# Last halved gathers of a PEER layer: each issue made to wait for an earlier landing

## The chip, the cores and the metric

The kernel runs on all 8 NeuronCores of one Trainium2 chip. Each core computes 32 of the 256 tokens from its own copies of the inputs; nothing is exchanged. A time is the device time of the slowest core in microseconds (us).

## The reference, cut to what matters

The kernel computes one decoder layer. The first part (adaLN modulation, a combined input projection, eight MLA heads and eight block-sparse heads, an output projection) is untouched and ends some 115 us before the end. The part around the change is the channel sub-layer, PEER retrieval over 16,384 single-neuron experts:

```
def peer_ffn(h, w_pq, sub_keys, u_tab, v_tab):
    ...
    best, pos = lax.top_k(cand, K)                      # K = 16 of 256 candidates, 8 heads
    expert = jnp.take_along_axis(cand_idx, pos, axis=-1)
    gate = jax.nn.softmax(best, axis=-1)
    ...
        a = jnp.einsum('btd,bthkd->bthk', hb, u_tab[eb])   # dot of h with each chosen u row
        a = jax.nn.gelu(a, approximate=False) * gb
        return jnp.einsum('bthk,bthkd->btd', a, v_tab[eb]) # weighted sum of the v rows
...
x = x + gt_f * peer_ffn(...)
return rmsnorm(x, g_final)
```

A token has 8 heads of 16 experts, so 128 rows of u and of v, 1,024 floats each. A core reads 32 x 128 x 8 KB = 33.6 MB of table rows.

## The kernel before, in words

**Picks.** The 128 partitions hold 32 tokens x 4 groups of two heads, and each partition has 32 *picks* (`SLOTS`). One pick is one row of `uv_tab` for every partition; u and v of an expert lie side by side there, so a row is 8 KB and a pick 1 MB. Picks go in 8 batches of 4 (`BATCH`).

**Gathers.** GpSimd (POOL) issues them as indirect DMAs, which run on DMA queue q0. Picks 0 to 27 (`WHOLE`) are fetched whole, one DMA each (L412). The last batch, picks 28 to 31, is fetched in halves (L421): first the four u halves (table 0), then the four v halves (table 1), 0.5 MB each. In this text they are u0 to u3 and v0 to v3. Issues are made in the order of the program.

**Ring.** The destination `G` has 10 slots of 8 KB per partition. Pick p reuses the slot of pick p - 10, so its issue waits on `s_vdone`, which TensorE raises after the v products of each pick. `half_place` puts u0 to u3 in the slots of picks 18 and 19, and v0 to v3 in those of picks 20 and 21, two halves to a slot.

**Landings.** Each whole gather raises `s_gather[slot]` by 16 (picks 26 and 27 have slots 6 and 7), each half its own `s_half[table][r]`.

**Consumers.** VectorE (DVE) waits for each pick's landing and takes the dot of its u part with h (L857, 1.2 us a pick). After four dots ScalarE applies GELU (L552), DVE multiplies by the gate (L860) and spreads the weights into `WSEL` (L863). TensorE (PE) then adds up the v parts, eight matmul records a pick (L1171). In the last batch PE waits for each v half by itself, and runs twelve matmul records with no use of their result ahead of it (L1165). Behind v3 come a product with a gate, the last residual and norm (L869 to L875) and the store of the output by SyncE (SP, L391).

**What else uses the DMA engines.** SP's weight loads run on queue q1 from the start; its last issue is at 131 us, and they have landed by 158 us. From there to the final store the gathers of q0 are alone, apart from small instruction fetches.

Of the kernel before, what the change touches and what calls it, by code (L numbers as in the profile page):

```python
# [103 lines left out]
BATCH = 4  # L104
BATCHES = SLOTS // BATCH
GATHER_RING = 10
WHOLE = SLOTS - BATCH
# [16 lines left out]
def half_place(table, pick):  # L124


    behind, half = divmod(table * BATCH + pick - WHOLE, 2)
    return (WHOLE + behind) % GATHER_RING, half, WHOLE + behind - GATHER_RING


def build(nc, const, bias, xT, w_ada, w_ckv, w_mk, w_q, w_mv, w_uq, w_ukv, w_out,
# [147 lines left out]
    with ExitStack() as ctx:  # L279
        PS = ctx.enter_context(nc.psum_tensor("PS", [P, 8, 512], F32))  # L280

        def sem(name):
            return ctx.enter_context(nc.semaphore(name))
# [8 lines left out]
        s_gather = [sem(f"s_gather{i}") for i in range(GATHER_RING)]  # L292
        s_half = [[sem(f"s_half{t}{i}") for i in range(BATCH)] for t in range(2)]
# [100 lines left out]
        @block.gpsimd  # L394
        def _(pool):
            nc.gpsimd.memset(ONES[:], 1.0).then_inc(s_ones, 1)
            nc.gpsimd.memset(QM[:], 0.0).then_inc(s_zeroq, 1)
            for k in range(TOPK):
                ins = nc.gpsimd.memset(IOTA[:, k:k + 1], float(k))
            ins.then_inc(s_iota, 1)  # L400

            pool.wait_ge(s_zq, 1)
            nc.gpsimd.memset(QN[:], 0.0).then_inc(s_zeron, 1)  # L403


            for pick in range(WHOLE):
                if pick % TOP == 0:
                    pool.wait_ge(s_pick, pick // TOP + 1)
                if pick >= GATHER_RING:
                    pool.wait_ge(s_vdone, pick - GATHER_RING + 1)  # L410
                slot = pick % GATHER_RING
                pool.indirect_dma_start(G[:, slot, :], None, uv_tab,  # L412
                                        bass.IndirectOffsetOnAxis(ap=EXPERT[:, pick:pick + 1], axis=0),
                                        bounds_check=EXPERTS - 1).then_inc(s_gather[slot], 16)

            pool.wait_ge(s_halfrow, 1)
            for table in range(2):
                for r in range(BATCH):
                    slot, half, was = half_place(table, WHOLE + r)
                    pool.wait_ge(s_vdone, was + 1)  # L420
                    pool.indirect_dma_start(G[:, slot, half * D:(half + 1) * D], None,  # L421
                                            uv_tab.rearrange("e (two d) -> (e two) d", two=2),
                                            bass.IndirectOffsetOnAxis(ap=HALF_ROW[:, table, r:r + 1], axis=0),
                                            bounds_check=2 * EXPERTS - 1).then_inc(s_half[table][r], 16)
# [850 lines left out]
```

## Time and profile before

| | |
|---|---|
| time, median of 3 runs | 263.75 us (262.22 to 266.06) |
| the profiled execution's own time | 262.13 us |
| its span, slowest core (core 3) | 260.3 us |
| spans of the 8 cores | 258.1 to 260.3 us |
| data moved, mean rate | 83.26 MB, 320 GB/s |
| busy share: PE, DVE, ACT, POOL | 60%, 42%, 13%, 15% |
| gathers whole / halved | 28 of 1 MB / 8 of 0.5 MB |

The span runs from the first to the last instruction of a core. The difference of 1.8 us to the execution's own time lies around it. All rows below are of core 3 unless a row says another. In a list of instructions, the bracket at a row's end says how long the engine had been idle and what ended that. In a list of windows, the last three columns are the granted TensorE clock (1.0 is 2.4 GHz), the mean busy share of the 16 DMA engines, and the rate.

### The profile page before, as it was taken

The numbers are of one execution on the slowest core, as the hardware profiler recorded it, in microseconds if no ns is written. First come the engines' busy times: TensorE is split into PE (matmuls) and PEld (weight loads), VectorE is DVE, ScalarE is ACT, GpSimd is POOL, SyncE is SP. The second block draws the span as 40 slices with busy tenths as digits, with TensorE's granted clock in tenths as the row PEclk, the third lists the DMA queues.
The fourth block names the chain that finished last, engine by engine and source line by source line (L and its number), as shares of the span: only waits on it lengthen the run. The fifth ranks groups of instructions, "written<-read, shape, count | busy, mean of one in ns | idle before, by whom it ended". The sixth has DMA issues, their size and how long they took to land.

```text
span 260.3 us, 3221 instructions; the slowest of 8 cores (258.1 to 260.3 us)
## 1 busy us (share of the span) xinstructions
PE 156.9 (60%) x1331; PEld 88.2 (34%) x1331; DVE 108.9 (42%) x264; ACT 34.0 (13%) x79; POOL 38.6 (15%) x59
## 2 busy tenths in 40 slices
PE   0499459999999995399945872050413324050752
PEld 0265228778774442334523530020101102020421
DVE  0527329004022047500317998434354434344723
ACT  1504011301151204002010302000000000000020
POOL 2000000000000000000000573050606051723000
PEclk9999855999999999655995565555757555755695
DMA  6999999999999999999999999999999999999940
GB/s 150 309 326 335 346 328 360 320 340 338 330 342 325 340 334 351 334 341 351 322 355 324 350 344 330 342 320 342 341 346 334 349 344 337 339 354 316 309 176 20
DMA packets 11398, 83.26 MB, mean 320 GB/s; under 512 B 1268, under 2 KB 1524, under 8 KB 2680
## 3 DMA queue, kind: packets, MB, share of 16 engines
q1 hardware_dynamic: 6048, 49.29, 56.3%
q0 software_dynamic: 5184, 33.56, 37.9%
q10 hardware_dynamic: 152, 0.22, 0.4%
q8 instruction: 10, 0.16, 0.2%
q14 instruction: 4, 0.03, 0.0%
HBM read 82.93 MB, written 0.13 MB: 319 GB/s over the span
## 4 chain that ended last, share of the span: by engine, by line
DMA 54%; PE 30%; DVE 6%; issue 4%; POOL 2%; SPq 1%; POOLq 1%; ACT 1%; DVEq 0%
DMA G<-uv_tab,EXPERT 24%; DMA ADA<-w_ada 14%; DMA G<-uv_tab,HALF_ROW 7%; PE PS L968 5%; DMA W_C<-w_ckv 5%; DMA W_PQ<-w_pq 4%; PE PS L952 4%; PE PS L1171 4%; PE PS L899 3%; PE PS L1111 2%; PE PS L913 2%; POOL G L412 2%; DVE G L857 1%; PE PS L995 1%; PE PS L1002 1%
## 5 line engine op out<-in xcount | busy, mean ns | idle before, releaser
L1171 PE MATMUL PS<-G,WSEL 128*32 128x256 f32 x256 | 28.6, 613 | 63.8 <-DVE WSEL L863 62.6
L857 DVE CUSTOM_DVE_ANT_0 G<-G,PS 128x1024 f32<-128x1024 f32 x32 | 39.0, 1220 | 45.5 <-DMA G<-uv_tab,EXPERT 42.9
L412 POOL DMA_INDIRECT G<-uv_tab,EXPERT x28 | 28.7, 1023 | 122.3 <-DVE EXPERT L804 74.3
L1171 PEld LDWEIGHTS PS<-G,WSEL 128*32 128x32 f32 x256 | 10.4, 162 | 81.5 <-DVE WSEL L863 68.8
L899 PE MATMUL PS<-ADA,SILUR 128*32 128x256 f32 x160 | 15.4, 533 | 4.9 <-DMA ADA<-w_ada 4.9
L968 PE MATMUL PS<-XT,W_MK 128*128 128x256 f32 x64 | 14.5, 382 | 0.0
L1045 PE MATMUL PS<-W_MV,XT 128*128 128x512 f32 x32 | 14.2, 595 | 0.0
L886 PE MATMUL PS<-CONST,SELV 32*128 32x256 f32 x16 | 8.0, 619 | 10.0 <-DVE SELV L579 10.0
L552 ACT ACTIVATE GE<-DOT 128x4 f32<-128x4 f32 x8 | 1.6, 205 | 90.3 <-DVE DOT L857 90.3
L968 PEld LDWEIGHTS PS<-XT,W_MK 128*128 128x128 f32 x64 | 12.0, 190 | 2.0 <-issue 0.4
L403 POOL MEMSET QN<- 128x512 f32 x1 | 0.5, 524 | 69.0 <-PE PS L995 69.0
L952 PE MATMUL PS<-XT,W_C 128*128 128x256 f32 x32 | 10.0, 490 | 0.8 <-DMA W_C<-w_ckv 0.8
L899 PEld LDWEIGHTS PS<-ADA,SILUR 128*32 128x32 f32 x160 | 5.5, 140 | 13.4 <-DMA ADA<-w_ada 7.6
L1134 PE MATMUL PS<-W_PQ,H2T 128*32 128x128 f32 x128 | 6.0, 346 | 5.3 <-DMA W_PQ<-w_pq 5.3
L421 POOL DMA_INDIRECT G<-uv_tab,HALF_ROW x8 | 8.0, 1002 | 6.9 <-PE PS L1171 5.0
L952 PEld LDWEIGHTS PS<-XT,W_C 128*128 128x128 f32 x32 | 8.1, 256 | 2.8 <-DMA W_C<-w_ckv 1.2
L1045 PEld LDWEIGHTS PS<-W_MV,XT 128*128 128x128 f32 x32 | 6.0, 190 | 7.1 <-issue 7.0
L886 PEld LDWEIGHTS PS<-CONST,SELV 32*128 32x128 f32 x16 | 3.9, 282 | 12.1 <-DVE SELV L579 10.0
L899 PE MATMUL PS<-LATE_ADA,SILUR 128*32 128x256 f32 x64 | 5.2, 462 | 3.6 <-DMA LATE_ADA<-w_ada 3.6
L1134 PEld LDWEIGHTS PS<-W_PQ,H2T 128*32 128x32 f32 x128 | 4.4, 137 | 7.0 <-DMA W_PQ<-w_pq 5.4
L1111 PE MATMUL PS<-W_OUT,OT 128*32 128x256 f32 x64 | 6.0, 559 | 0.5 <-DVE OT L764 0.5
L747 DVE SCALAR_TENSOR_TENSOR GATED<-ADA,SILU,GATED 128x1024 f32<-128x1024 f32 x4 | 5.1, 1284 | 1.9 <-DMA ADA<-w_ada 1.9
(230 smaller groups left out, 205.4 us busy)
## 6 DMA issues: line engine op xcount, KB each, us to landing
ADA<-w_ada SPq DMA_DIRECT2D x12, 1024.0 KB, 17.0
LATE_ADA<-w_ada SPq DMA_DIRECT2D x6, 1024.0 KB, 24.0
W_Q<-w_q SPq DMA_DIRECT2D x2, 2560.0 KB, 29.9
W_OUT<-w_out SPq DMA_DIRECT2D x2, 2048.0 KB, 25.1
SPARE_ADA<-w_ada SPq DMA_DIRECT2D x4, 1024.0 KB, 31.2
W_PQ<-w_pq SPq DMA_DIRECT2D x4, 1024.0 KB, 13.9
W_UQ<-w_uq SPq DMA_DIRECT2D x1, 2304.0 KB, 42.4
EARLY_ADA<-w_ada SPq DMA_DIRECT2D x2, 1024.0 KB, 20.1
```

The lines of the kernel that those rows point to most:

```text
L412: pool.indirect_dma_start(G[:, slot, :], None, uv_tab, bass.IndirectOffsetOnAxis(ap=EXPERT[:, pick:pick + 1], axis=0), bounds_check=EXPERT ...
L421: pool.indirect_dma_start(G[:, slot, half * D:(half + 1) * D], None, uv_tab.rearrange("e (two d) -> (e two) d", two=2), bass.IndirectOffse ...
L857: V.tensor_tensor_reduce(g, g, hrep, 1.0, 0.0, ALU.mult, ALU.add, DOT[:, pick:pick + 1]).then_inc(s_dot, 1)
L886: return mm(o, SELV[r, v * Q4:(v + 1) * Q4, :].rearrange("p j t -> p (j t)"), SMALL[r, :], start=True, stop=stop)
L899: ins = mm(PS[quarter(j), ADA_BANK[v], 0:DQ], SILUR[:, k, :], ada_tile(m)[:, side * D + j * DQ:side * D + (j + 1) * DQ], start=False, stop ...
L913: ins = mm(PS[:, 2, 0:T], ONES[:], SQ[:, k, :], start=(k == 0), stop=(k == KD - 1))
L952: ins = mm(PS[:, 2, i * T:(i + 1) * T], W_C[:, k, i * P:(i + 1) * P], XT[:, k, :], start=(k == 0), stop=(k == KD - 1))
L968: ins = mm(PS[:, 4 + i // 2, i % 2 * T:(i % 2 + 1) * T], W_MK[:, i, k, :], XT[:, k, :], start=(k == 0), stop=(k == KD - 1))
L1045: ins = mm(PS[:, bank, :], XT[:, k, n * P:(n + 1) * P], W_MV[:, k, :], start=(k == 0), stop=(k == KD - 1))
L1111: ins = mm(PS[quarter(j), 5, 0:DQ], OT[:, a, quarter(q)], W_OUT[:, k, j * DQ:(j + 1) * DQ], start=(k == 0), stop=(k == KD - 1))
L1134: ins = mm(PS[quarter(s), 6, c], H2T[:, a, quarter(j)], W_PQ[:, h, k, s * P:(s + 1) * P], start=(k == 0), stop=(k == KD - 1))
L1171: ins = mm(PS[quarter(j), 4, 0:DQ], WSEL[:, b % 2, r, :], g[:, j * DQ:(j + 1) * DQ], start=(pick == 0), stop=(pick == SLOTS - 1))
```

## The change

Each of the eight halved issues gets one more wait. u0 and u1 wait until pick 26 has landed whole, u2 and u3 until pick 27 has. Each v half waits until the u half of the same pick has landed. Issue order, sizes, slots and consumers stay.

```
                 for r in range(BATCH):
                     slot, half, was = half_place(table, WHOLE + r)
                     pool.wait_ge(s_vdone, was + 1)
+                    if table == 0:
+                        last = WHOLE - BATCH // 2 + r // 2
+                        pool.wait_ge(s_gather[last % GATHER_RING], 16 * (last // GATHER_RING + 1))
+                    else:
+                        pool.wait_ge(s_half[0][r], 16)
                     pool.indirect_dma_start(G[:, slot, half * D:(half + 1) * D], None,
```

## Rows read from the trace of the kernel before

**Rows 1.** The page, chain that ended last: shares of the span, then by line.
```profile
DMA 54%; PE 30%; DVE 6%; issue 4%; POOL 2%; SPq 1%; POOLq 1%; ACT 1%; DVEq 0%
DMA G<-uv_tab,EXPERT 24%; DMA ADA<-w_ada 14%; DMA G<-uv_tab,HALF_ROW 7%; PE PS L968 5%; DMA W_C<-w_ckv 5%; DMA W_PQ<-w_pq 4%; PE PS L952 4%; PE PS L1171 4%; PE PS L899 3%; PE PS L1111 2%; PE PS L913 2%; POOL G L412 2%; DVE G L857 1%; PE PS L995 1%; PE PS L1002 1%
```

**Rows 2.** The chain in order of time: start us, us, what; its end.
```profile
233.52 0.33 issue
233.85 1.00 POOL G L421
...
236.39 17.67 DMA G<-uv_tab,HALF_ROW
...
254.10 1.12 PE PS L1171 x8
```

**Rows 3.** POOL's instructions by time: pick 26, pick 27, u0, v0, v3.
```profile
220.18 1.00 POOL L412 DMA_INDIRECT G<-uv_tab,EXPERT  x1 [7.51 <-PE PS L1171]
221.45 1.00 POOL L412 DMA_INDIRECT G<-uv_tab,EXPERT  x1 [0.27 <-issue]
222.73 1.00 POOL L421 DMA_INDIRECT G<-uv_tab,HALF_ROW  x1 [0.27 <-issue]
...
232.58 1.00 POOL L421 DMA_INDIRECT G<-uv_tab,HALF_ROW  x1 [5.03 <-PE PS L1171]
...
236.39 1.00 POOL L421 DMA_INDIRECT G<-uv_tab,HALF_ROW  x1 [0.27 <-issue]
```

**Rows 4.** DVE's instructions by time: dots of picks 26, 27, u0, u3, then WSEL.
```profile
237.62 1.22 DVE L857 CUSTOM_DVE_ANT_0 G<-G,PS 128x1024 f32<-128x1024 f32 x1 [2.03 <-DMA G<-uv_tab,EXPERT]
...
240.28 1.22 DVE L857 CUSTOM_DVE_ANT_0 G<-G,PS 128x1024 f32<-128x1024 f32 x1 [1.43 <-DMA G<-uv_tab,EXPERT]
...
242.63 1.22 DVE L857 CUSTOM_DVE_ANT_0 G<-G,PS 128x1024 f32<-128x1024 f32 x1 [0.36 <-DMA G<-uv_tab,HALF_ROW]
...
248.52 1.22 DVE L857 CUSTOM_DVE_ANT_0 G<-G,PS 128x1024 f32<-128x1024 f32 x1 [1.18 <-DMA G<-uv_tab,HALF_ROW]
...
250.22 0.29 DVE L863 TENSOR_TENSOR WSEL<-WT,SAME 128x128 f32<-128x128 f32 x1
```

**Rows 5.** PE's matmuls by time: v1, v2 and v3.
```profile
251.59 0.64 PE L1171 MATMUL PS<-G,WSEL 128*32 128x256 f32 x8 [0.38 <-DMA G<-uv_tab,HALF_ROW]
252.84 1.08 PE L1171 MATMUL PS<-G,WSEL 128*32 128x256 f32 x8 [0.61 <-DMA G<-uv_tab,HALF_ROW]
254.10 1.08 PE L1171 MATMUL PS<-G,WSEL 128*32 128x256 f32 x8 [0.19 <-DMA G<-uv_tab,HALF_ROW]
```

**Rows 6.** Windows: 5 us of whole rows, 12 us mostly of halves.
```profile
225.00:230.00 5.00, 0.00 (x0) 0.00 (x0) 2.46 (x4) 0.11 (x1) 2.01 (x3) 0.54 0.98 341
237.00:249.00 12.00, 6.43 (x44) 3.58 (x44) 7.06 (x13) 0.20 (x1) 0.39 (x1) 0.63 0.98 309
```

**Rows 7.** Windows of 1 us at the end of the gathers.
```profile
248.00:249.00 1.00, 0.76 (x4) 0.33 (x2) 0.48 (x1) 0.00 (x0) 0.00 (x0) 1.00 0.97 299
249.00:250.00 1.00, 0.00 (x0) 0.00 (x0) 0.75 (x2) 0.20 (x1) 0.00 (x0) 1.00 0.79 287
250.00:251.00 1.00, 0.43 (x8) 0.16 (x8) 0.45 (x2) 0.99 (x1) 0.00 (x0) 1.00 0.45 184
251.00:252.00 1.00, 0.62 (x12) 0.16 (x8) 0.00 (x0) 0.49 (x2) 0.00 (x0) 1.00 0.18 74
252.00:253.00 1.00, 0.39 (x10) 0.17 (x8) 0.00 (x0) 0.00 (x0) 0.00 (x0) 0.85 0.13 53
253.00:254.00 1.00, 0.92 (x8) 0.03 (x4) 0.00 (x0) 0.00 (x0) 0.00 (x0) 0.50 0.05 20
```

**Rows 8.** POOL's first gather, then queues in 145.8:149.9 and in 149.9:151.
```profile
145.82 1.15 POOL L412 DMA_INDIRECT G<-uv_tab,EXPERT  x1 [74.35 <-DVE EXPERT L804]
...
q1 hardware_dynamic: 193, 1.43, 97.7%
...
q0 software_dynamic: 26, 0.21, 65.8%
q1 hardware_dynamic: 29, 0.16, 40.8%
```

**Rows 9.** Core 2: its first gather, then queues in 146.5:149.1 and in 149.2:150.
```profile
146.56 1.15 POOL L412 DMA_INDIRECT G<-uv_tab,EXPERT  x1 [75.68 <-DVE EXPERT L804]
...
q1 hardware_dynamic: 117, 0.84, 91.7%
...
q0 software_dynamic: 7, 0.06, 44.0%
```

**Rows 10.** The output's store, issue to landing: name, issuer, KB, us.
```profile
out<-RES SPq DMA_DIRECT2D x1, 128.0 KB, 1.7
```

## The prediction, made before the changed kernel had run

> **What bounds the kernel now.** I read the chain of waits first. Over the whole span 54% of it is DMA, and the two gather groups alone hold 31% [rows 1]. At its end [rows 2] the chain goes from the issue of v3 straight through 17.67 us of transfer to the last eight matmul records at 254.10. So the end is set by when v3's data land, and anything else in this stage counts only if it moves that landing.
>
> POOL's rows come next [rows 3]. u0 is issued at 222.73, v0 at 232.58 and v3 at 236.39. DVE's rows tell when things land, since DVE starts a dot as soon as its row is there [rows 4]: pick 26 at 237.6, pick 27 at 240.3, u0 by 242.6, u3 at 248.5. All eight issues are therefore made before pick 26 has landed, 15 to 26 us ahead of use. The eight halves queue up, and the DMA engines go from one to the next without a gap.
>
> The windows say the same from the engines' side. They are 0.98 busy both in whole rows and in halves, at 341 and 309 GB/s [rows 6]. The stage is bound by the rate at which 16 busy engines move data, not by issue, DVE or PE. Then comes a feature that the averages hide [rows 7]: the rate falls from 287 to 20 GB/s between 249 and 254. The 16 engines don't end together. The missing shares of 249 to 254 add up to 0.21 + 0.55 + 0.82 + 0.87 + 0.95 = 3.4 us, so the mean engine ends 3.4 us ahead of the last one. Those last ones deliver v1, v2 and v3 about 1.25 us apart [rows 5], against 0.524 MB / 309 GB/s = 1.70 us for a half while all are at work.
>
> **What the change removes, adds and moves.** No byte and no instruction is removed. Eight waits are added on POOL, where nothing but these eight issues stands behind them, and nobody waits for POOL except through the landings. The waits bind with certainty: u0's moves from 222.73 to behind 237.6. The old waits for slots are met by 232.6 [rows 3], so they no longer matter.
>
> *Issue times.* From a release to the start of the issue POOL takes 0.34 us (0.33 of it in [rows 2]), and issues stand 1.27 us apart [rows 3]. Pick 26 lands at 237.62, so u0 is issued at 237.96 and u1 at 239.23. Pick 27 lands at 240.28: u2 at 240.62, u3 at 241.89. POOL is free for v0 at 243.16.
>
> *From issue to the first data.* The trace of before has no gather issued into an idle queue. The nearest are the first ones, beside weight loads that fill the engines. On core 3 not one q0 packet moves up to 149.9, and 26 do in the next 1.1 us: 4.1 us after the issue [rows 8]. On core 2 none moves within 2.5 us, and seven in the 0.9 us from 2.6 us on [rows 9]. Below, POOL's instruction alone takes 1.0 us [rows 3]; the output store needs 1.7 us from issue to landing on SP's queue [rows 10], so 2.7 us for both is an estimate for a small transfer. Bounds: 1.0 and 4.1 us. I take 2.9, nearer to core 2 and the store, because at 238 one transfer is left in the queues instead of a filled one.
>
> *The gap.* u0's first data then flow at 237.96 + 2.9 = 240.9. The mean engine has run out of work about 3 us ahead of pick 27's last, near 237.3. Most engines so stand idle for about 3.5 us that they worked through before. This is the cost.
>
> *The data.* 8 x 0.524 = 4.19 MB at 309 GB/s [rows 6] take 13.6 us; at the 341 of whole rows, 12.3. I take 13.6, since the packets are those of halves. Four outstanding halves cover 4 x 1.70 = 6.8 us, and from a landing to the next data it is 0.34 + 2.9 = 3.2 us, so after the restart the engines should not run dry.
>
> *The return.* While most engines idle, the late ones catch up, and all start u0 nearly together. The 3.4 us by which the mean engine led at the end [rows 7] shrink; some lead will build up again in 13 us. I take 0.5 us (bounds 0 and 3.4).
>
> *Sum.* 240.9 + 13.6 + 0.5 = 255.0 for v3, against 254.1 now: 0.9 us later. The gap of 3.5 is nearly paid by the 2.9 us of lead that end up as work. Hidden edits cost nothing: u3 would land near 248 as before, and WSEL is written 1.7 us behind u3's dot start [rows 4], well ahead of v3. The last matmuls take 1.08 us at a clock of 0.50 (1.2 GHz) and would take 0.64 at 1.00 [rows 5, 7]; at worst nothing, at best 0.4 us is gained there. The profiled time becomes 262.1 + 0.9 = 263.0 us. That execution lies 1.6 us below the median of the runs shown, 263.75; against the median I forecast **264.6 us**.
>
> *A rule against this change.* The trace shows that 17.67 us of issue-to-landing cost nothing while the queue is full, because the engines were 0.98 busy all through [rows 2, 6]. The Trainium skill, "DMA: Bandwidth & Descriptors", section "Rules for kernel authors", says to issue a DMA early and wait on its semaphore late, so that the fixed cost overlaps; by that the change exposes one fixed cost, as my sum has it. Its section "Anatomy of one DMA — SWDGE (gpsimd) path" gives about 2.0 us plus bytes / 436e3 for one DMA, an estimate of 3.2 us for half a megabyte from issue to landing; by it v3 would land near 254.1, no change at all, and no run here shows that cost yet.
>
> **Rival 1: even engines win.** The restart aligns all engines, and the halves then run as fast as POOL hands them over. v0 to v3 are issued at 243.2 to 247.0; with 2.5 us to first data [rows 9] and 1.24 us for a half on an engine that isn't crowded [rows 5], v3 lands at 250.7, 3.4 us earlier: 260.4 us against the median. For it: late engines do run faster when others stop. Against it: this needs 0.524 MB per 1.27 us, 413 GB/s, over ten microseconds, where busy engines made 309 to 341 [rows 6]. At 341 GB/s and no lead it is 240.5 + 12.3 = 252.8, 1.3 us earlier. Together: 1 to 3.4 us faster, chance 0.16.
>
> **Rival 2: the trip of a half is too long for four outstanding.** A v half is issued only when the *slowest* engine has finished its u half. The trip is 0.34 + 4.1 + 1.7 us plus the lead of the mean engine. From 6.8 us on (four halves' data), the engines run dry before every v half. With half the lead of before, 1.7 us, the trip is 7.8: u3 lands at 241.9 + 7.5 = 249.4, v3 at 249.4 + 7.8 = 257.2, 3.1 us later. With the full 3.4, v3 lands at 260.6, 6.5 us later: 270.3 us, slower by over 2%. For it: 4.1 us was measured on core 3 [rows 8]. Against: a late engine still has work queued, so its lead and the delay overlap. Chance 0.2 for more than 2.5 us later, of which 0.08 for more than 5.3.
>
> **Rival 3: the waits change nothing**, because the engines are served from elsewhere. Excluded, as q0 has no other work than these gathers after pick 27, and the issue moves by 15 us.
>
> **How the numbers follow.** My forecast, between 1.0 us earlier and 2.5 us later, has a chance of 0.64. A difference of 2%, 5.3 us, is about what a measurement of this kernel can tell from no change. No case reaches it on the fast side; 0.02 is left for the spread of the runs (262.2 to 266.1). Slower by more than 2% is the far part of rival 2, 0.08, and 0.01 for the spread. Range: the low end 261.2 takes in most of rival 1, the high end 268.3 the nearer part of rival 2 (4.5 us later). With the most likely case alone it would be 262.8 to 266.3.
>
> **What would show it.** POOL's eight halved issues at about 238 to 247, with DMA named as the releaser of u0, u2 and most v halves. A dip of the DMA share between 237 and 241, to a mean near a third (step *gap*), then 0.95 or more to about 253. A steep end, with missing shares of about 1 us instead of 3.4 (step *return*). Issue to landing of the halves 5 to 7 us instead of 17.7 to 22. If u0's dot starts before 242.3 the delay is below 2.5 us; if after 244, above 4. A share below 0.9 between 244 and 250 would make rival 2 right; more than 370 GB/s there, rival 1. The forecast is wrong if v3's matmuls start before 253 or after 256.6.

## The result, and the profile after

The changed kernel takes 266.50 us (median of 5 runs, 266.08 to 267.42), the kernel before 262.37 us in the same comparison (261.86 to 266.06). The ratio is 1.0154, 95% interval 1.0126 to 1.0182. It is slower, by 4.0 us by that ratio, clear of the measurement's spread but under 2%. The forecast was 264.6 us (range 261.2 to 268.3), 0.9 us slower: the direction and the range held, and the size was more than four times too small. The range held only by the margin that it kept for rival 2: the prediction's most likely case alone allowed 262.8 to 266.3 us. The forecast also started from a median of 263.75 us for the kernel before, where five runs gave 262.37, so it is 1.9 us from the time but 3.1 us from the difference.

The profiled execution took 266.32 us, with spans of 260.6 to 264.5 us. All rows here and below are of the slowest core of their kernel, core 5 for the changed one. POOL's eight halved issues come first (columns: start us, duration us, engine, line, what; in the bracket the idle time before and what ended it). They answer to [rows 3]:

```profile
239.55 1.00 POOL L426 DMA_INDIRECT G<-uv_tab,HALF_ROW  x1 [16.11 <-DMA G<-uv_tab,EXPERT]
240.82 1.00 POOL L426 DMA_INDIRECT G<-uv_tab,HALF_ROW  x1 [0.27 <-issue]
242.09 1.00 POOL L426 DMA_INDIRECT G<-uv_tab,HALF_ROW  x1 [0.27 <-issue]
243.37 1.00 POOL L426 DMA_INDIRECT G<-uv_tab,HALF_ROW  x1 [0.27 <-issue]
244.85 1.00 POOL L426 DMA_INDIRECT G<-uv_tab,HALF_ROW  x1 [0.48 <-PE PS L1176]
249.37 1.00 POOL L426 DMA_INDIRECT G<-uv_tab,HALF_ROW  x1 [3.52 <-DMA G<-uv_tab,HALF_ROW]
250.65 1.00 POOL L426 DMA_INDIRECT G<-uv_tab,HALF_ROW  x1 [0.27 <-issue]
253.00 1.00 POOL L426 DMA_INDIRECT G<-uv_tab,HALF_ROW  x1 [1.35 <-DMA G<-uv_tab,HALF_ROW]
```

From core 3 before to core 5 after, u0 moved from 222.7 to 239.6 and v3 from 236.4 to 253.0. The releaser "PE" of v0 is an attribution: the slot's PE work was done long before, and u0's landing came just ahead. DVE's dots, which start as data land, answer to [rows 4]: picks 26 and 27, then u0, u1, u3.

```profile
238.71 1.22 DVE L862 CUSTOM_DVE_ANT_0 G<-G,PS 128x1024 f32<-128x1024 f32 x1 [1.86 <-DMA G<-uv_tab,EXPERT]
...
241.18 1.22 DVE L862 CUSTOM_DVE_ANT_0 G<-G,PS 128x1024 f32<-128x1024 f32 x1 [1.25 <-DMA G<-uv_tab,EXPERT]
...
244.03 1.22 DVE L862 CUSTOM_DVE_ANT_0 G<-G,PS 128x1024 f32<-128x1024 f32 x1 [0.86 <-DMA G<-uv_tab,HALF_ROW]
...
248.55 1.22 DVE L862 CUSTOM_DVE_ANT_0 G<-G,PS 128x1024 f32<-128x1024 f32 x1 [3.29 <-DMA G<-uv_tab,HALF_ROW]
...
252.18 1.22 DVE L862 CUSTOM_DVE_ANT_0 G<-G,PS 128x1024 f32<-128x1024 f32 x1 [1.12 <-DMA G<-uv_tab,HALF_ROW]
```

u0 needs 4.5 us from issue to landing, u1, issued 1.27 us later, 7.7. The windows show why (the last two columns are the busy share of the 16 DMA engines and GB/s). They answer to [rows 6, 7]:

```profile
233.00:238.00 5.00, 2.23 (x24) 0.66 (x16) 1.91 (x4) 0.00 (x0) 0.00 (x0) 0.50 0.99 342
238.00:239.00 1.00, 0.00 (x0) 0.00 (x0) 0.29 (x1) 0.00 (x0) 0.00 (x0) 0.50 0.78 328
239.00:240.00 1.00, 0.00 (x0) 0.00 (x0) 0.94 (x2) 0.00 (x0) 0.45 (x1) 0.50 0.35 147
240.00:241.00 1.00, 0.00 (x0) 0.00 (x0) 0.00 (x0) 0.00 (x0) 0.73 (x2) 0.50 0.04 16
241.00:242.00 1.00, 0.00 (x0) 0.00 (x0) 0.82 (x1) 0.00 (x0) 0.82 (x1) 0.50 0.65 98
242.00:243.00 1.00, 0.00 (x0) 0.00 (x0) 0.69 (x4) 0.20 (x1) 0.91 (x1) 0.50 0.90 328
243.00:244.00 1.00, 0.78 (x8) 0.40 (x12) 0.17 (x1) 0.00 (x0) 0.73 (x2) 0.50 0.48 115
244.00:245.00 1.00, 1.00 (x16) 0.46 (x12) 0.96 (x1) 0.00 (x0) 0.52 (x2) 0.50 0.62 123
245.00:257.00 12.00, 8.77 (x48) 4.76 (x40) 4.40 (x10) 1.69 (x3) 3.86 (x4) 0.60 0.95 288
257.00:258.00 1.00, 0.64 (x8) 0.16 (x8) 0.00 (x0) 0.00 (x0) 0.00 (x0) 0.99 0.19 78
```

There are two dips, one before u0's data and one at 243 to 245 between u0 and u1. The first is the larger: from 238 to 242 the missing shares add up to 2.2 us, from 242 to 245 to 1.0. Then the engines are 0.95 busy at 288 GB/s, where [rows 6] had 0.98 and 309. The end is steep: 0.95 busy up to 257, and all done 1.2 us later, against the fall of five microseconds in [rows 7]. Behind v3's landing nothing changed: from the start of the last eight matmul records to the end of the span it is 6.2 us before and 6.3 after. The chain's end (start us, us, what):

```profile
238.82 0.53 issue
...
243.37 8.79 DMA G<-uv_tab,HALF_ROW
...
253.00 5.20 DMA G<-uv_tab,HALF_ROW
...
258.24 1.13 PE PS L1176 x8
```

**The balance over all eight cores.** The record of every DMA packet (start, duration, size) gives three terms per core, and I average them over the cores. *Gap*: idle engine time, as a mean over the 16 engines, from 228 us to 5 us before the last data. *Tail*: the same for the last 5 us. *Packet*: the mean duration of the 1,024 packets of 4 KB that make up the halves; an engine moves 8 x 8 = 64 of them. *Last data*: when the last packet ends.

| kernel | gap us | tail us | packet ns | last data us |
|---|---|---|---|---|
| before | 0.2 | 2.2 | 199 | 253.1 |
| changed | 3.7 | 0.9 | 214 | 256.0 |

The gap costs 3.5 us, the tail gives back 1.3, and the packets cost 64 x 15 ns = 1.0: 3.2 us together, and the last data came 2.9 us later. On core 5, whose data end last in both kernels, it was 3.8 (254.1 to 257.9), close to the 4.0 us of the time. Such a balance is bookkeeping: idle time and work must add up to the end. It says where the time went; what caused it is for the experiments.

Of the gap of 3.7 us, 2.5 lie ahead of u0's first data and 0.9 in the four microseconds behind it, where the second dip is; core 5 has the deepest second dip.

**The lead of the engines, measured.** The trace records sixteen increments for each landing, which I take as one for each engine. Over the cores where all are recorded, the mean increment of pick 26 comes 2.3 us ahead of the last one before and 2.2 after, the first one 3.9 and 3.8 us ahead. So the engines' lead is there long before the end. For u0 it is 2.4 us (mean) before and 0.3 after the restart, and for v3 2.3 and 0.7: the restart lines the engines up, and part of the lead builds up again.

### The profile page after: what moved, and what is told of

It is laid out like the page before. It is cut to its first block, busy times and chain, and to the rows that moved or that the text cites. A ratio compares the mean times of both kernels' runs of the same rounds, so it can differ in the third digit from the quotient of the medians.

```text
span 264.5 us, 3228 instructions; the slowest of 8 cores (260.6 to 264.5 us)
## 1 busy us (share of the span) xinstructions
PE 166.8 (63%) x1331; PEld 94.3 (36%) x1331; DVE 108.9 (41%) x264; ACT 34.2 (13%) x79; POOL 38.6 (15%) x59
## 4 chain that ended last, share of the span: by engine, by line
DMA 46%; PE 42%; DVE 6%; issue 4%; POOL 1%; ACT 0%; POOLq 0%; SPq 0%; DVEq 0%
DMA G<-uv_tab,EXPERT 28%; PE PS L973 7%; PE PS L1050 6%; DMA W_C<-w_ckv 6%; DMA G<-uv_tab,HALF_ROW 5%; DMA W_PQ<-w_pq 4%; PE PS L957 4%; DMA CONST<-const 3%; PE PS L1176 3%; PE PS L904 3%; PE PS L1007 2%; PE PS L1116 2%; PE PS L891 2%; PE PS L918 2%; PE PS L1056 2%
## 5 line engine op out<-in xcount | busy, mean ns | idle before, releaser
L904 PE MATMUL PS<-ADA,SILUR 128*32 128x256 f32 x160 | 14.8, 514 | 4.6 <-DMA ADA<-w_ada 4.6
L973 PE MATMUL PS<-XT,W_MK 128*128 128x256 f32 x64 | 17.6, 440 | 0.0
L1050 PE MATMUL PS<-W_MV,XT 128*128 128x512 f32 x32 | 17.3, 702 | 0.0
L973 PEld LDWEIGHTS PS<-XT,W_MK 128*128 128x128 f32 x64 | 14.0, 222 | 3.0 <-issue 0.5
L891 PE MATMUL PS<-CONST,SELV 32*128 32x256 f32 x16 | 7.3, 571 | 9.7 <-DVE SELV L584 9.7
L1050 PEld LDWEIGHTS PS<-W_MV,XT 128*128 128x128 f32 x32 | 7.0, 222 | 8.9 <-issue 8.8
L1139 PE MATMUL PS<-W_PQ,H2T 128*32 128x128 f32 x128 | 7.1, 393 | 2.4 <-DMA W_PQ<-w_pq 1.9
L1139 PEld LDWEIGHTS PS<-W_PQ,H2T 128*32 128x32 f32 x128 | 5.1, 156 | 4.1 <-DMA W_PQ<-w_pq 2.6
L1170 PE MATMUL PS<-MASK,ONES 128*128 128x256 f32 x12 | 5.5, 647 | 1.7 <-DMA G<-uv_tab,HALF_ROW 1.7
L1000 PE MATMUL PS<-W_Q,XT 128*32 128x128 f32 x64 | 6.0, 307 | 0.0
```

Of the source, the lines that this page charges most:

```text
L891: return mm(o, SELV[r, v * Q4:(v + 1) * Q4, :].rearrange("p j t -> p (j t)"), SMALL[r, :], start=True, stop=stop)
L904: ins = mm(PS[quarter(j), ADA_BANK[v], 0:DQ], SILUR[:, k, :], ada_tile(m)[:, side * D + j * DQ:side * D + (j + 1) * DQ], start=False, stop ...
L973: ins = mm(PS[:, 4 + i // 2, i % 2 * T:(i % 2 + 1) * T], W_MK[:, i, k, :], XT[:, k, :], start=(k == 0), stop=(k == KD - 1))
L1000: ins = mm(PS[quarter(j), 7, 0:P], own, W_Q[:, k, c], start=(k == 0), stop=(k == KD - 1))
L1050: ins = mm(PS[:, bank, :], XT[:, k, n * P:(n + 1) * P], W_MV[:, k, :], start=(k == 0), stop=(k == KD - 1))
L1139: ins = mm(PS[quarter(s), 6, c], H2T[:, a, quarter(j)], W_PQ[:, h, k, s * P:(s + 1) * P], start=(k == 0), stop=(k == KD - 1))
```

## The experiments

Ratios are to the kernel before, which ran beside each of them, with 95% intervals.

**Only the u halves wait** (the v branch removed).

```
-                    else:
-                        pool.wait_ge(s_half[0][r], 16)
```

> Only the u halves wait (u0, u1 for pick 26, u2, u3 for pick 27); the v halves are issued right behind. Theory A (the cost is the gap at the restart: landing of 26, 0.9 us to the issue, 1.7 us to first data): the whole gap stays, the v halves then come in time, so 1.5 to 3 us slower than before, some 264.5 to 265.5 against 262.4, and v3's landing at 255.5 to 257 on the slowest core. Theory B (the cost is the trip of each v half behind its fellow, four outstanding are too few): this kernel is within 1 us of before. Theory C (the start of a gather into idle engines is drawn out by VectorE's work at that time): the second dip, between u0 and u1, is still there.

Measured: 264.95 us against 261.46, ratio 1.0132 (1.0084 to 1.0180), 3.5 us. The u waits alone bring nearly the whole loss. Of theory C's sign little is to be seen: on the slowest core the share is 0.93, 0.87 and 0.92 in the three microseconds from 242 on, without a second dip. With no v wait, the trip of a half behind its fellow (theory B) is out as the main cause.

**Only the v halves wait.**

```
-                    if table == 0:
-                        ...
-                    else:
+                    if table == 1:
                         pool.wait_ge(s_half[0][r], 16)
```

> Only the v halves wait, each for its u fellow; the u halves are issued at 223 to 227 as before. Theory A: no gap, since at u0's landing three u halves (1.6 MB, 5 us) are still under way and v0's data come 0.9 + 1.7 us behind that landing; within 0.7 us of before. Theory B: 2 to 4 us slower, DMA share under 0.9 from 245 on. On theory A the mean engine's lead at the end may even shrink, by up to 2 us.

Measured: 262.41 us, ratio 1.0030 (1.0002 to 1.0058), about 1 us. The expectation's 0.7 was a little low, and its "no gap" was wrong: all eight cores had gaps, of 0.7 to 3.2 us. The largest was core 2's, where v0 was issued at 243.89 and the engines ran dry behind the u halves.

```profile
243.00:250.00 7.00, 6.43 (x44) 3.81 (x44) 5.47 (x12) 1.69 (x3) 4.02 (x4) 0.66 0.57 169
```

A share of 0.57 over 7 us is 3 us of idling. Near its end the same core moved 410 GB/s, faster than any stretch of the kernel before that is shown here.

```profile
251.00:252.00 1.00, 0.00 (x0) 0.00 (x0) 0.00 (x0) 0.00 (x0) 0.00 (x0) 1.00 1.02 410
```

On average over the cores the gap was 1.6 us and the tail gave back 1.4.

**The same number of waits, for landings long past.**

```
+                    for last in (18 + 4 * table,):
+                        pool.wait_ge(s_gather[last % GATHER_RING], 16 * (last // GATHER_RING + 1))
```

> All eight issues carry one more wait as in the changed kernel, but for landings long past (pick 18 for u, pick 22 for v). If the waits' own instructions cost something, the issues stand more than 1.27 us apart; since the queue is full even then, all theories expect the time of before within 0.3%.

Measured: 261.12 us, ratio 0.9984 (0.9955 to 1.0012). A wait that is already met costs nothing here; issues stay 1.27 us apart.

**Paced two picks earlier**, up to 4 MB outstanding.

```
+                    for last in (24 + r // 2 + 2 * table,):
+                        pool.wait_ge(s_gather[last % GATHER_RING], 16 * (last // GATHER_RING + 1))
```

> Paced, but two picks earlier: u0, u1 wait for pick 24, u2, u3 for 25, v0, v1 for 26, v2, v3 for 27, so up to 4 MB are outstanding instead of 2. Theory A and B: a restart takes 2.6 us and 4 MB cover 12 us, so no gap opens: the time of before within 0.5 us. A theory that pacing itself (fewer queued descriptors) slows the engines expects 0.5 to 2 us slower with the DMA share near 0.98.

Measured: 261.57 us, ratio 1.0013 (0.9984 to 1.0042). Pacing as such costs nothing. Packets took 198 ns, as before.

**The changed kernel with short dots.** Left out: all but 8 columns of the dots of picks 26 to 31.

```
+                    n = D if pick < WHOLE - 2 else 8
+                    V.tensor_tensor_reduce(g[:, 0:n], g[:, 0:n], hrep[:, 0:n], 1.0, 0.0, ALU.mult, ALU.add,
```

> The changed kernel, with the dots of picks 26 to 31 taken over 8 columns instead of 1,024 (left out: the rest of those dots), so VectorE is nearly idle from 238 on. Theory C (VectorE's dots hold up the descriptors or slow the packets of a restarting gather): u0's issue to first data stays 1.7 us, the second dip of the DMA share behind u0 goes, a half takes 1.65 us instead of 1.9, and the time falls by 1.5 to 3 us to about 262. Theory D (the engines themselves are slower per packet while their queue is short, whatever VectorE does): dip and rate stay, time within 0.7 us of the changed kernel's, 1.2 to 1.7% over before.

Measured: 265.27 us against 261.30, ratio 1.0135 (1.0113 to 1.0158). The times fit theory D; the changed kernel's 1.0154 lies inside the interval. Theory C expected 1.5 to 3 us back. Its slowest core is the clearest witness against C: u0 is issued at 240.53, DVE does dots of 0.16 us, and yet the engines start worse than above.

```profile
242.00:243.00 1.00, 0.00 (x0) 0.00 (x0) 0.55 (x4) 0.20 (x1) 0.83 (x1) 0.50 0.40 29
243.00:244.00 1.00, 0.87 (x11) 0.41 (x15) 0.07 (x1) 0.00 (x0) 0.86 (x1) 0.50 0.45 98
244.00:245.00 1.00, 1.00 (x16) 0.54 (x12) 0.00 (x0) 0.00 (x0) 0.69 (x2) 0.50 0.95 279
```

Theory C's statement that u0's first data come 1.7 us behind the issue also fell: it was 2.2 us on this core and 2.6 on core 2.

**The kernel before with the same short dots** (left out: the same), the control.

> The kernel before with the same short dots (left out: the rest of the dots of picks 26 to 31), the control. All theories: the queue is full, the end is set by v3's landing, so the time of before within 0.3%.

Measured: 261.26 us, ratio 1.0000 (0.9980 to 1.0019), as expected: DVE's dots are not on the path of either kernel.

**Six halves outstanding instead of four.**

```
-                    if table == 0:
-                        last = WHOLE - BATCH // 2 + r // 2
+                    if table == 0 or r < 2:
+                        last = WHOLE - 3 + (table * BATCH + r) // 2
...
-                        pool.wait_ge(s_half[0][r], 16)
+                        pool.wait_ge(s_half[0][r - 2], 16)
```

> Each wait one pick (two halves) earlier than in the changed kernel, so six halves' data may be outstanding instead of four: u0, u1 behind pick 25, u2, u3 behind 26, v0, v1 behind 27, v2 behind u0, v3 behind u1. Eight halves deep cost nothing (+0.1%), four deep 1.5%. Restart of 2.6 us against the 3.1 us of one more whole pick in the queue: the latest engine never runs dry, the earliest ones (3 us ahead) just do. Theory A: 0 to 0.8 us slower. Theory D adds up to 1 us by slower packets.

Measured: 261.50 us, ratio 1.0001 (0.9984 to 1.0018). One pick more in the queue takes the whole loss away. Theory A's 0 to 0.8 us holds at its low end. The slowest core still has a dip, with a gap of 2.6 us, and its tail pays back part: it is 0.85 busy up to 252, then done in little more than a microsecond. The other seven cores have gaps of 0.1 to 0.9 us.

```profile
236.00:237.00 1.00, 0.00 (x0) 0.00 (x0) 0.41 (x2) 0.00 (x0) 0.97 (x1) 1.00 0.18 74
237.00:238.00 1.00, 0.00 (x0) 0.00 (x0) 0.36 (x1) 0.00 (x0) 0.73 (x2) 0.61 0.08 29
...
251.00:252.00 1.00, 0.64 (x8) 0.16 (x8) 0.00 (x0) 0.00 (x0) 0.00 (x0) 1.00 0.85 311
252.00:253.00 1.00, 0.31 (x8) 0.16 (x8) 0.00 (x0) 0.00 (x0) 0.00 (x0) 1.00 0.42 172
```

**The halves unpaced, whole picks 26 and 27 paced instead.**

```
+                if pick >= WHOLE - 2:
+                    pool.wait_ge(s_gather[(pick - 2) % GATHER_RING], 16 * ((pick - 2) // GATHER_RING + 1))
```

> The halves are not paced at all; instead whole picks 26 and 27 wait for the landings of 24 and 25, the same two-deep restart but one stage earlier and on whole rows, with the queue filled again behind it. Theory A (the cost is mostly the one gap at the restart): 1.5 to 2.5 us slower, as the mean engine idles some 2 us at 231 to 234, and a half takes 1.65 us again from 240 on. Theory D (slow while the queue is short): slower packets only up to about 238. If the cost is special to the halves: within 0.7 us of before.

Measured: 265.02 us against 261.30, ratio 1.0136 (1.0106 to 1.0166), 3.6 us by the ratio, above the expected 1.5 to 2.5. The loss is not special to halves. The queue is full again by 240, but a dry spell of 5 us at a share of 0.23 had come before it.

```profile
230.00:235.00 5.00, 3.22 (x32) 1.19 (x24) 2.46 (x4) 0.00 (x0) 1.56 (x2) 0.50 0.23 85
...
240.00:252.00 12.00, 6.52 (x44) 3.67 (x44) 5.87 (x13) 0.20 (x1) 4.56 (x5) 0.66 0.98 291
```

With the queue full it is 291 GB/s at 0.98 busy. Over all eight cores the mean from 240 to 250 is 290 GB/s, against 311 before, at shares of 0.97 or more against 0.93 to 0.98. So "packets are slower while the queue is short" (theory D) doesn't describe all of the slowing either.

**One wait in all, ahead of u0**, for pick 25, 26 or 27; the seven other issues follow freely.

```
             pool.wait_ge(s_halfrow, 1)
+            pool.wait_ge(s_gather[25 % GATHER_RING], 16 * (25 // GATHER_RING + 1))
```

> One wait in all: u0 waits for pick 25's landing, the seven others follow 1.27 us apart. On the dose theory (cost = time from the mean engine's running dry, near 237.3, to u0's first data, less the lead that disappears at the end): data at 235.2 + 0.9 + 1.7, ahead of 237.3, no gap, within 0.3% of before; perhaps 0.3 us faster as the engines' lead shrinks.

> One wait: u0 waits for pick 26's landing, the rest follows in a burst. Dose theory: data near 240.2, a gap of 2.9 us on the mean engine, of which 1.3 us return as a shorter tail and 1 us more is lost in slower packets: 2.5 to 3.5 us slower (1.0 to 1.35%), as with only the u waits. If u2's wait for pick 27 or the v waits were the cost: within 1 us of before.

> One wait: u0 waits for pick 27's landing, 2.6 us later than in the run with pick 26. Dose theory: the gap is 2.6 us longer on every engine with no lead left to give back, so 2.6 us slower than that run, 5 to 6 us over before (2.0 to 2.4%). If a restart has a fixed price whatever its length: the time of the run with pick 26.

> The changed kernel once more, on the chip of the three runs above: 1.2 to 1.8% over before. Against the run with one wait for pick 26 it shows what the seven other waits add: 0 to 1 us.

Measured, all four beside each other, the kernel before at 261.34 us:

| waits | time us | ratio (interval) |
|---|---|---|
| u0 for pick 25 | 261.75 | 1.0012 (0.9992 to 1.0033) |
| u0 for pick 26 | 265.52 | 1.0158 (1.0115 to 1.0200) |
| u0 for pick 27 | 267.88 | 1.0253 (1.0210 to 1.0296) |
| all eight, the changed kernel | 265.18 | 1.0143 (1.0100 to 1.0185) |

This settles it. A single wait for pick 26 costs as much as all eight waits. Moved to pick 25, 3.9 us earlier as a mean over the cores, it is free. Moved to pick 27, its issue stands 2.1 us later as a mean and 3.0 us later on the slowest core (238.46 and 241.47 below), and the time is 2.4 us longer: from there on the price runs nearly one to one with the delay, and is not fixed per restart. For pick 26 the measured 4.2 us are above the expected 2.5 to 3.5; for pick 27, 6.5 above 5 to 6. The seven other waits were to add 0 to 1 us; the changed kernel is 0.3 us the faster of the two, which the intervals cannot tell from nothing.

POOL's first halved issue and the following windows, of the kernel with the wait for pick 26, show the first dip, u0's data, and the second dip although u1 was issued at 239.77:

```profile
238.46 1.00 POOL L422 DMA_INDIRECT G<-uv_tab,HALF_ROW  x1 [16.24 <-issue]
239.77 1.00 POOL L422 DMA_INDIRECT G<-uv_tab,HALF_ROW  x1 [0.30 <-issue]
...
239.00:240.00 1.00, 0.00 (x0) 0.00 (x0) 0.00 (x0) 0.00 (x0) 0.70 (x2) 0.50 0.04 16
240.00:241.00 1.00, 0.00 (x0) 0.00 (x0) 0.83 (x1) 0.00 (x0) 0.77 (x1) 0.50 0.60 119
241.00:242.00 1.00, 0.00 (x0) 0.00 (x0) 0.69 (x4) 0.20 (x1) 0.93 (x1) 0.50 0.93 381
242.00:243.00 1.00, 0.79 (x8) 0.40 (x12) 0.39 (x2) 0.00 (x0) 0.70 (x2) 0.50 0.43 82
243.00:244.00 1.00, 1.00 (x16) 0.47 (x12) 1.00 (x2) 0.00 (x0) 0.69 (x2) 0.50 0.59 94
```

And with the wait for pick 27, five microseconds at a share of 0.03:

```profile
241.47 1.00 POOL L422 DMA_INDIRECT G<-uv_tab,HALF_ROW  x1 [18.81 <-issue]
...
238.00:243.00 5.00, 0.30 (x4) 0.20 (x8) 2.91 (x6) 0.21 (x1) 1.23 (x2) 0.50 0.03 13
```

**The same balance for the experiments.** Control is the mean of the two kernels whose waits cannot matter (inert waits, and short dots without the change). "Sum" is gap plus tail plus 64 packets, against the control.

| kernel | gap us | tail us | packet ns | sum us | last data us, against control |
|---|---|---|---|---|---|
| control | 0.2 | 2.4 | 198 | | 251.8 |
| changed, once more | 3.8 | 1.0 | 218 | +3.4 | +3.4 |
| changed, short dots | 4.1 | 0.9 | 208 | +3.0 | +3.2 |
| four deep, u only | 3.6 | 1.4 | 216 | +3.6 | +3.7 |
| v only | 1.6 | 1.0 | 198 | -0.1 | +0.2 |
| six deep | 0.8 | 0.9 | 209 | -0.3 | +0.1 |
| eight deep | 0.2 | 2.0 | 198 | -0.5 | +0.1 |
| whole picks paced | 3.2 | 1.4 | 212 | +2.9 | +3.2 |
| one wait, pick 25 | 0.5 | 1.4 | 210 | +0.1 | +0.2 |
| one wait, pick 26 | 4.1 | 1.2 | 218 | +3.9 | +4.0 |
| one wait, pick 27 | 6.0 | 1.2 | 216 | +5.7 | +5.8 |

Each row is one profiled execution. The three terms account for the last data to within 0.6 us in every row. Nine of the ten ended with a tail of 0.9 to 1.4 us instead of 2.4: lining the engines up does pay, but it pays little more than 1 us, once, and no kernel here turned that into a shorter time.

## Why the prediction was right or wrong, point by point

- **What bounds the kernel** held. v3's landing set the end, POOL, DVE and PE did not (the control with short dots: 1.0000). One reading was a slip on which nothing rests: from issue to landing the halves took 17.7 to 22.0 us on core 3, not "15 to 26 us ahead of use".
- **Issue times** missed by half a microsecond. From landing to issue it is 0.87 us, not 0.34: on the slowest core pick 26 has landed at 238.68, its dot starts at 238.71, and u0 starts at 239.55. A wait that is really waited for puts 0.53 us between itself and the next instruction of POOL (the chain above), where [rows 2] had 0.33, and a second pair of short instructions comes on top.
- **From issue to first data** was taken too long. On seven of eight cores it was 1.7 to 1.9 us and on one 2.0 us; I had 2.9. The first gathers [rows 8, 9], beside full engines, were the wrong neighbour. Together, 2.6 us instead of 3.2 from landing to first data, so the path should have been shorter.
- **The gap** of 3.5 us was measured as 3.5 us (0.2 to 3.7), which is luck, as two misses cancelled. The first dip was shorter than thought (2.5 us), because the restart was quicker and because the mean engine finished pick 27 only 2.3 us ahead of the last on core 3, not 3. The rest, most of it the second dip behind u0, was not foreseen. I had concluded from 6.8 us of cover that "the engines should not run dry". The cover begins only when several halves are really under way: on core 5 the engines finished u0 between 243.3 and 244.0, and the packets of u1 began at 243.7, 2.9 us behind u1's issue.
- **The return is the step that failed most.** I booked 2.9 us (3.4 on core 3, down to 0.5). Over the cores the tail was only 2.2, and 0.9 of it stayed: 1.3 us came back, 1.6 less than booked. Core 3 was the core with the largest tail [rows 7], and so the wrong one to take for all.
- **The data** missed too. I took the rate of the halves before, 309 GB/s. After a restart packets took 214 ns instead of 199, 1.0 us over the eight halves.
- **The sum** becomes 3.5 - 1.3 + 1.0 = 3.2 us with the measured terms, where the prediction's were 3.5 - 2.9 = 0.6 (0.9 by its times); the slowest core adds the rest of the 4.0.
- **Its own signs** were mixed. It called itself wrong if v3's matmuls start after 256.6; they started at 258.24. The measured 4.0 us also lie outside its most likely case (1.0 us earlier to 2.5 later, chance 0.64). The steep end came as told. A start of u0's dot after 244 was to mean a delay above 4 us; it started at 244.03, and the delay to first data was 1.7 us. The dip came at 238 to 242, not at 237 to 241.
- **The rule on early issue** (the Trainium skill, "DMA: Bandwidth & Descriptors", section "Rules for kernel authors") pointed the right way, and the eight-deep kernel shows its condition here: late issue is free as long as the queue of every engine lasts longer than the restart. The estimate from the section "Anatomy of one DMA — SWDGE (gpsimd) path", 3.2 us for half a megabyte, is below what the changed kernel shows: u0 took 4.5 us on core 5, and 4.3 us on core 7 is the lowest issue to landing recorded there.
- **Rival 1** (even engines win) was half there: the engines did end together, for 1.3 us, but at 288 GB/s from 245 on where it needed 413 over ten microseconds; the 410 GB/s above lasted for two. **Rival 2** (trip too long) named a loss of the size that came, more than 2.5 us, from the wrong place: without any v wait the loss was nearly the same (3.5 us), and the share from 244 to 250 was 0.92, not below 0.9. That the range held is owed to the room made for this rival. **Rival 3** was rightly excluded.

**What stays open.** Why packets are 10 to 20 ns longer after a restart, why u1's data lag u0's by more than the distance of their issues, and why some engines lead. The short dots rule out DVE as the main cause. A short queue is not all of it, since the kernel with paced whole rows is slow with a full one.

## What to carry to other kernels

In this DMA-bound stage a late issue had as much slack as the queue held *for the engines that are ahead*, not for the one whose landing is waited for. At pick 26 the mean engine was 2.3 us and the first one 3.9 us ahead, and one wait at the wrong pick cost 1.6%. Count the restart (0.9 + 1.7 us here, and a smaller second dip behind it) against that slack before an issue is tied to a landing, and leave one more transfer outstanding than the plain sum asks for: one pick more was free here. If the tail of uneven engines is to be won back, measure it on all cores first.

## What the runs showed of the hardware that I had not expected

- An indirect gather into idle engines shows its first data 1.7 to 2.0 us after POOL's instruction starts (eight cores of the changed kernel), and then a trickle: on core 5 data began at 241.25, and the window of 241 to 242 has 98 GB/s. A next shortfall follows 2 us later. A restart is a ramp, not a step.
- The two cores of a pair drift apart in the changed kernel. In its profiled execution cores 0, 3, 5 and 6 had spans of 263.6 to 264.5 us, cores 1, 2, 4 and 7 spans of 260.6 to 260.9, one of each in every pair 0-1, 2-3, 4-5, 6-7. The windows from 238 to 244 agree: shares of 0.41 to 0.53 on the slow four, 0.60 to 0.81 on the others. So clean a split is that of one execution; over its five executions the two of a pair differed by 0.5 to 3.9 us, 2.5 as a mean, where the kernel before had 1.2 to 1.5 as means beside the experiments. The kernel with one wait for pick 26, as slow, had 1.4. The Trainium skill, "Trainium Kernel Development and Optimization", section "NeuronCore Architecture", gives each pair of cores one HBM; that the pair's sharing causes the split is not shown by any run here.
- An unmet wait on a landing costs POOL 0.87 us to the next issue, one already met nothing that could be measured.
